# A decoder block on one core: the gated linear attention cut into chunks of 64 tokens with carried states, instead of whole tiles of 128

## The chip, the core and the metric

The kernel runs on one core of one Trainium2 chip. The metric is the device time of one execution in microseconds. The core has TensorE (matrix products into PSUM), VectorE (DVE in the rows), ScalarE (ACT), GpSimd (POOL), SyncE (SP, which here only issues DMAs) and 16 DMA engines.

## The reference, cut to what matters

All inputs and the output are float32. There are 256 tokens of width 1024. One block is computed: RMS norm, a projection to eight parts, a group of four heads of gated linear attention (GLA), a group of four heads of causal softmax attention (one block of 256 keys, so plain causal attention), a projection back with a residual, and a SwiGLU feed-forward of width 2816 with its own norm and residual; a last norm ends it. The change is in the GLA part alone:

```python
GLA_CHUNK = 64                       # dk = 64, dv = 128, four heads
log_a = jax.nn.log_sigmoid(g_low @ w_gate_up + b_gate) / 16.0
q = rs(q) * (dk ** -0.5); k = rs(k); v = rs(v)      # rs: into 4 chunks of 64 tokens
b = jnp.cumsum(rs(log_a), axis=3)                   # inside each chunk
b_last = b[:, :, :, -1:, :]
q_dec = q * jnp.exp(b)
k_inv = k * jnp.exp(-b)
a = jnp.where(causal, q_dec @ k_inv.T, 0.0)         # 64 x 64 for each chunk
o_intra = a @ v
k_to_end = k * jnp.exp(b_last - b)
u = k_to_end.T @ v                                  # 64 x 128 for each chunk
chunk_decay = jnp.exp(b_last)
s_prev = scan(lambda s, d, u: d * s + u)            # the state before each chunk
o_inter = q_dec @ s_prev
return o_intra + o_inter
```

## The kernel before

The program is written engine by engine, with semaphores. Two token tiles of 128 (`T = 2`) are processed. All large products are split: each float32 weight w is cast to a float32r part `w_hi` (ScalarE, line 782) and a remainder `w_lo` (VectorE, line 997, `split`), activations likewise (`aT_hi`, `aT_lo`), and `product` (lines 430 to 435) does three float32r matmuls of 128x128 by 128x512. Weights stream in units of 1 MB: 12 units for the projection in (six blocks of 512 columns: q and k of GLA, q, k and v of MoBA, v and the output gate of GLA), 4 for the projection out, then 33 for the feed-forward. SyncE loads a unit into one of three `raw` buffers once its last user's split is done; the split halves go into a ring of six.

TensorE's order is written out by hand. `in_unit(u)` runs the 24 matmuls of a unit, 12 for each token tile, and small attention steps are put between them: `midway[u]` after the first tile, `after[u]` behind the unit (lines 707 to 717): cumulate in unit 3, gla_transposed after 4, moba_transposed in 6 and 7, gla_scores after 6, moba_scores after 7, probs_transposed in 9, moba_outputs after 9, gla_updates in 10, then heads_transposed(0) and gla_outputs in 11. Next come four out_products of the MoBA heads, heads_transposed(1) before the last of them, four of the GLA heads, and the feed-forward. ScalarE's and VectorE's orders are written to match. The attention steps use plain float32 matmuls and the PSUM tensor `aux` (four banks of 512 columns), the block products `acc`.

In this kernel GLA does not work in chunks of 64: each tile of 128 tokens is one chunk. `cumulate` (lines 533 to 541) multiplies `log_a` by triangular matrices. `tri_mid` gives the sum relative to the middle of the tile (for q_mid and k_mid), `tri_rest` the sum from a token to the end of tile 0 (for k_end), `tri_cum` the sum from the start of tile 1 (for q_cum). Three exps follow on ScalarE (lines 839 to 841), four products on VectorE (lines 1086 to 1091), ten transposes on TensorE (`gla_transposed`) with copies into `qdT` (zero-padded, one plane for each head of a pair), `kiT` and `qcT`. `gla_scores` makes the 128x128 scores, which a copy under `gla_mask` takes. `gla_updates` (line 610) makes the one state, that of tile 0, for a pair of heads at once (128 rows, of which each head's half is kept), VectorE copies it (line 1156), and `gla_outputs` (lines 614 to 627) adds scores times values and, in tile 1, `qcT` times state.

Behind the states VectorE norms the MoBA heads (line 1140), which heads_transposed(0) waits for, and splits units 15 and 16; `consts_built` is GpSimd's signal that the triangles stand (line 396).

Of the kernel before, what the change touches and what calls it, by code (L numbers as in the profile page):

```python
# [30 lines left out]
MID = P // 2  # L31
# [50 lines left out]
def build_block(nc, x, positions, norm1_gain, w_in, w_gate_up, b_gate, gla_out_gain, moba_out_gain,  # L82
# [6 lines left out]
    with ExitStack() as ctx:  # L89
        def sb(name, shape, dt=f32):  # L90
            return ctx.enter_context(nc.sbuf_tensor(name, [P, *shape], dt))
# [18 lines left out]
        tri_mid = sb("tri_mid", [P])  # L110
        tri_cum = sb("tri_cum", [P])
        tri_rest = sb("tri_rest", [P])
        gla_mask = sb("gla_mask", [P])
# [23 lines left out]
        qcT = sb("qcT", [PAIRS, P])  # L137
        state = sb("state", [HEADS, DV])
# [26 lines left out]
        q_mid, k_mid = (reuse_c[:, 512 * i:512 * i + 512].rearrange("p (t n) -> p t n", t=T) for i in range(2))  # L165
        k_end, q_cum = (reuse_c[:, 1024 + QK * i:1024 + QK * (i + 1)] for i in range(2))
# [192 lines left out]
        def _(pool):  # L359
            n_seq = [0]  # L360

            def then(ins):

                n_seq[0] += 1
                ins.then_inc(pool_seq, 1)
                pool.wait_ge(pool_seq, n_seq[0])
# [10 lines left out]
            nc.gpsimd.memset(state[:, :, :], 0.0)  # L377
            nc.gpsimd.memset(tri_mid[:, :], 1.0 / TAU)
# [3 lines left out]
            nc.gpsimd.memset(causal[:, :], 0.0)  # L382
            then(nc.gpsimd.memset(minus_half[:, :], -0.5))
            for tri in (tri_mid[:, :], tri_cum[:, :], gla_mask[:, :]):
                nc.gpsimd.affine_select(out=tri, in_=tri, compare_op=ALU.is_ge, fill=0.0, base=0,
                                        pattern=[[1, P]], channel_multiplier=-1)
# [5 lines left out]

            nc.gpsimd.memset(tri_mid[0:MID, MID:P], 0.0)
            before_mid = tri_mid[0:MID, 0:MID]
            then(nc.gpsimd.memset(before_mid, -1.0 / TAU))
            nc.gpsimd.affine_select(out=before_mid, in_=before_mid, compare_op=ALU.is_ge, fill=0.0, base=-1,
                                    pattern=[[-1, MID]], channel_multiplier=1).then_inc(consts_built, 1)
# [31 lines left out]
        def _(pe):  # L429
# [89 lines left out]
            def transposes(bank, blocks):  # L519

                for n, src in enumerate(blocks):
                    last = nc.tensor.transpose(aux[:, bank, n * P:(n + 1) * P], src, ident[:, :])  # L522
                return last
# [9 lines left out]
            def cumulate():  # L533

                pe.wait_ge(log_a_ready, 1)
                pe.wait_ge(consts_built, 1)
                for t in range(T):
                    nc.tensor.matmul(aux[:, 2, t * QK:(t + 1) * QK], tri_mid[:, :], log_a[:, t, :], start=True, stop=True)
                for t, tri in enumerate((tri_rest, tri_cum)):
                    last = nc.tensor.matmul(aux[:, 3, t * QK:(t + 1) * QK], tri[:, :], log_a[:, t, :], start=True, stop=True)  # L540
                last.then_inc(cum_in_psum, 1)

            def gla_transposed():
                pe.wait_ge(gla_ops_ready, 3)
                for bank, src in ((1, q_mid), (2, k_mid)):
                    transposes(bank, [src[:, t, pair * P:(pair + 1) * P] for pair in range(PAIRS)
                                      for t in range(T)]).then_inc(glaT_in_psum, 1)
                transposes(0, [q_cum[:, pair * P:(pair + 1) * P] for pair in range(PAIRS)]).then_inc(glaT_in_psum, 1)

            def moba_transposed(which):  # L550
                pe.wait_ge(rotated, which + 1)
                if which == 0:
                    pe.wait_ge(glaT_by_act, 3)
                else:
                    pe.wait_ge(mT_by_act, 1)
                    pe.wait_ge(mT_by_dve, 1)
                for n, bank in enumerate((3, 0)):
                    transposes(bank, [m_rot[:, which, t, h, :] for h in (2 * n, 2 * n + 1)
                                      for t in range(T)]).then_inc(mT_in_psum, 1)
# [44 lines left out]
            def gla_updates():  # L604

                pe.wait_ge(block_ready, 10)
                pe.wait_ge(gla_ops_ready, 4)
                for pair in range(PAIRS):
                    cols = slice(pair * 2 * DV, (pair + 1) * 2 * DV)
                    last = nc.tensor.matmul(aux[:, 1, cols], k_end[:, pair * P:(pair + 1) * P], gv[:, 0, cols],  # L610
                                            start=True, stop=True)
                last.then_inc(update_in_psum, 1)

            def gla_outputs():


                pe.wait_ge(a_ready, 2)
                pe.wait_ge(states_ready, 2)
                for t in range(T):
                    for h in range(HEADS):  # L620
                        cols = slice(h * DV, (h + 1) * DV)
                        last = nc.tensor.matmul(aux[:, 1 + t, cols], a_gla[:, t, h, :], gv[:, t, cols],  # L622
                                                start=True, stop=t == 0)
                        if t:
                            last = nc.tensor.matmul(aux[:, 1 + t, cols], qcT[:, h // 2, :], state[:, h, :],
                                                    start=False, stop=True)
                    last.then_inc(gla_in_psum, 1)
# [135 lines left out]
        def _(act):  # L763
# [77 lines left out]
            nc.scalar.activation(reuse_c[:, 1024:1536], aux[:, 3, :], ACT.Exp).then_inc(cum_exp_ready, 1)  # L841
# [15 lines left out]
            act.wait_ge(glaT_in_psum, 3)  # L857
            nc.scalar.copy(qcT[:, :, :], aux[:, 0, 0:PAIRS * P].rearrange("p (a s) -> p a s", a=PAIRS)).then_inc(glaT_by_act, 1)
# [125 lines left out]
        def _(dve):  # L984
# [84 lines left out]
            def rotate(which):  # L1069
# [16 lines left out]
            nc.vector.scalar_tensor_tensor(out=q_mid, in0=gqk[:, :, 0:QK], scalar=float(DK) ** -0.5, in1=q_mid,  # L1086
                                           op0=ALU.mult, op1=ALU.mult).then_inc(gla_ops_ready, 1)
            nc.vector.tensor_tensor(k_mid, gqk[:, :, QK:2 * QK], k_mid, ALU.mult).then_inc(gla_ops_ready, 1)
            nc.vector.scalar_tensor_tensor(out=q_cum, in0=gqk[:, 1, 0:QK], scalar=float(DK) ** -0.5, in1=q_cum,
                                           op0=ALU.mult, op1=ALU.mult).then_inc(gla_ops_ready, 1)  # L1090
            nc.vector.tensor_tensor(k_end, gqk[:, 0, QK:2 * QK], k_end, ALU.mult).then_inc(gla_ops_ready, 1)
# [60 lines left out]
            for par in range(2):  # L1152
                rows = slice(par * DK, (par + 1) * DK)
                own = (aux[rows, 1, :], state[rows, :, :].rearrange("p h v -> p (h v)"))
                src, dst = (v.rearrange("p (a e v) -> p a e v", a=PAIRS, e=2)[:, :, par, :] for v in own)
                nc.vector.tensor_copy(dst, src).then_inc(states_ready, 1)
# [128 lines left out]
```

## Time and profile before

| | |
|---|---|
| three runs | 314.54 us median (314.29 to 314.65) |
| the profiled execution | 314.29 us, its span 312.3 us, granted clock 0.997 |
| TensorE (PE) busy | 301.4 us, 97%, 1424 matmul records |
| weight loads (PEld) | 251.2 us, 80% |
| VectorE | 178.9 us, 57% |
| ScalarE | 153.7 us, 49% |
| GpSimd | 21.9 us, 7% |
| DMA | 54.45 MB, mean 174 GB/s |

The span is from the first to the last instruction of the profiled execution. Busy shares are of the span. The end of a matmul record is modelled and overlaps the next one, so distances between matmuls are better read in the chain of waits, which follows the work that ended last in order of time and gives each piece the time that it adds.

### The profile page before, as it was taken

To read this page: it belongs to the slowest core of one execution; us is meant where nothing else is said; L and a number is where in the kernel's file an instruction comes from. 1 tells how busy PE (TensorE), PEld (TensorE's weight loads), DVE (VectorE), ACT (ScalarE), POOL (GpSimd) and SP (SyncE) were. 2 spreads that over 40 slices of the span, in tenths; PEclk is the share of its full clock that TensorE was granted. 3 is DMA by queue.
4 is the path that set the end of the run, shared out by engine and by line. 5 is a ranking of instruction groups with operands and counts; after the bars stand their busy time and mean duration, and the time that the engine had idled before them with its cause. 6 is when DMAs were issued, how large, how long until landed. Compare 5 with 4: busy or idle time off the path is not lost.

```text
span 312.3 us, 3865 instructions
## 1 busy us (share of the span) xinstructions
PE 301.4 (97%) x1424; PEld 251.2 (80%) x1424; DVE 178.9 (57%) x199; ACT 153.7 (49%) x185; POOL 21.9 (7%) x44
## 2 busy tenths in 40 slices
PE   5899999999999999999999999999999999999992
PEld 5787888888888888888888888888888888888881
DVE  0888979986686247645371809082635536280434
ACT  2978897568553437361533526070807152443124
POOL 7130100000202001500000000000000000000002
PEclk9999999999999999999999999999999999999998
DMA  7986386537744303928374564729090918330003
GB/s 224 367 277 244 118 295 206 192 134 270 253 148 139 134 0 82 309 81 283 123 242 163 184 220 137 266 72 331 18 376 9 326 77 274 129 134 0 0 2 135
DMA packets 36449, 54.45 MB, mean 174 GB/s; under 512 B 2834, under 2 KB 25540, under 8 KB 36436
## 3 DMA queue, kind: packets, MB, share of 16 engines
q1 hardware_dynamic: 36356, 54.24, 51.1%
q0 software_dynamic: 64, 0.03, 0.3%
q8 instruction: 8, 0.13, 0.2%
q14 instruction: 5, 0.04, 0.0%
q10 hardware_dynamic: 16, 0.00, 0.0%
HBM read 53.23 MB, written 1.05 MB: 174 GB/s over the span
## 4 chain that ended last, share of the span: by engine, by line
PE 94%; DMA 2%; DVE 1%; ACT 1%; issue 0%; SPq 0%; POOLq 0%; POOL 0%; DVEq 0%
PE acc L433 16%; PE acc L435 15%; PE acc L434 15%; PE aux L435 13%; PE aux L433 13%; PE aux L434 13%; PE aux L522 4%; DMA raw<-in_w_in 2%; PE aux L600 1%; DVE x_sb L1188 1%; PE aux L622 1%; PE aux L582 1%; PE aux L568 1%; DVE reuse_e L1246 0%; ACT reuse_e L974 0%
## 5 line engine op out<-in xcount | busy, mean ns | idle before, releaser
L997 DVE TENSOR_TENSOR w_lo<-raw,w_hi 128x2048 fp32r<-128x2048 f32 x48 | 107.9, 2287 | 15.2 <-ACT w_hi L782 15.2
L782 ACT CAST w_hi<-raw 128x2048 fp32r<-128x2048 f32 x48 | 89.7, 1912 | 6.5 <-PE acc L435 4.6
L433 PE MATMUL aux<-w_hi,aT_hi 128*128 128x512 f32 x176 | 69.7, 396 | 0.0
L435 PE MATMUL aux<-w_hi,aT_lo 128*128 128x512 f32 x176 | 68.8, 391 | 0.0
L434 PE MATMUL aux<-w_lo,aT_hi 128*128 128x512 f32 x176 | 68.5, 389 | 0.0
L433 PE MATMUL acc<-w_hi,aT_hi 128*128 128x512 f32 x136 | 54.9, 403 | 1.1 <-DVE w_lo L1013 1.1
L435 PE MATMUL acc<-w_hi,aT_lo 128*128 128x512 f32 x136 | 53.1, 391 | 0.0
L434 PE MATMUL acc<-w_lo,aT_hi 128*128 128x512 f32 x136 | 53.0, 390 | 0.0
L1220 DVE TENSOR_TENSOR pT_lo<-aux,pT_hi 128x512 fp32r<-128x512 f32 x10 | 6.9, 692 | 70.6 <-ACT pT_hi L943 70.6
L943 ACT CAST pT_hi<-aux 128x512 fp32r<-128x512 f32 x10 | 5.9, 587 | 76.5 <-PE aux L522 76.5
L435 PEld LDWEIGHTS aux<-w_hi,aT_lo 128*128 128x128 f32 x176 | 33.0, 188 | 7.1
L434 PEld LDWEIGHTS aux<-w_lo,aT_hi 128*128 128x128 f32 x176 | 33.1, 188 | 6.6
L433 PEld LDWEIGHTS aux<-w_hi,aT_hi 128*128 128x128 f32 x176 | 33.0, 188 | 6.5
L433 PE MATMUL acc<-w_hi,pT_hi 128*128 128x512 f32 x80 | 31.2, 390 | 0.0
L435 PE MATMUL acc<-w_hi,pT_lo 128*128 128x512 f32 x80 | 31.1, 389 | 0.0
L434 PE MATMUL acc<-w_lo,pT_hi 128*128 128x512 f32 x80 | 31.1, 389 | 0.0
L433 PEld LDWEIGHTS acc<-w_hi,aT_hi 128*128 128x128 f32 x136 | 25.6, 188 | 6.6 <-issue 1.6
L435 PEld LDWEIGHTS acc<-w_hi,aT_lo 128*128 128x128 f32 x136 | 25.5, 188 | 5.5
L434 PEld LDWEIGHTS acc<-w_lo,aT_hi 128*128 128x128 f32 x136 | 25.6, 188 | 4.9
L930 ACT ACTIVATE reuse_c<-aux,rstd 128x256 f32<-128x256 f32 x22 | 10.4, 473 | 26.3 <-PE aux L435 26.2
L434 PEld LDWEIGHTS acc<-w_lo,pT_hi 128*128 128x128 f32 x80 | 15.0, 188 | 3.1
L435 PEld LDWEIGHTS acc<-w_hi,pT_lo 128*128 128x128 f32 x80 | 15.0, 188 | 3.1
(170 smaller groups left out, 237.4 us busy)
## 6 DMA issues: line engine op xcount, KB each, us to landing
raw<-in_w_in SPq DMA_DIRECT2D x24, 512.0 KB, 4.9
raw<-in_w_ffn_gate SPq DMA_DIRECT2D x22, 512.0 KB, 4.4
raw<-in_w_ffn_up SPq DMA_DIRECT2D x22, 512.0 KB, 5.5
raw<-in_w_ffn_down SPq DMA_DIRECT2D x22, 512.0 KB, 5.8
raw<-in_w_out SPq DMA_DIRECT2D x8, 512.0 KB, 4.0
x_sb<-in_x SPq DMA_DIRECT2D x2, 512.0 KB, 3.8
out<-reuse_e SPq DMA_DIRECT2D x4, 256.0 KB, 2.4
reuse_a<-in_final_norm_gain SPq DMA_DIRECT2D x1, 512.0 KB, 4.7
```

What stands on the lines that cost most here:

```text
L433: nc.tensor.matmul(dst, left_hi[:, k, tok], right_hi, start=first, stop=False)
L434: nc.tensor.matmul(dst, left_hi[:, k, tok], right_lo, start=False, stop=False)
L435: return nc.tensor.matmul(dst, left_lo[:, k, tok], right_hi, start=False, stop=last)
L522: last = nc.tensor.transpose(aux[:, bank, n * P:(n + 1) * P], src, ident[:, :])
L568: last = nc.tensor.matmul(aux[:, bank, pair * SEQ:(pair + 1) * SEQ], kiT[:, pair, tok], qdT[:, pair, :, tok], start=True, stop=True)
L582: last = nc.tensor.matmul(aux[:, 2 + h // 2, (h % 2) * SEQ:(h % 2 + 1) * SEQ], mT[:, 0, h, P:SEQ], mT[:, 1, h, :], start=True, stop=True)
L600: last = nc.tensor.matmul(aux[:, bank, h * DV:(h + 1) * DV], probT[:, t + k, h, :], mv[:, k, h * DV:(h + 1) * DV], start=k == 0, stop=k == t)
L782: nc.scalar.copy(w_hi[:, slot % RING, :], raw[:, slot % RAW, :]).then_inc(hi_ready, 1)
L930: nc.scalar.activation(silu_g[:, t, :], aux[:, GATE_UP_BANKS[parity][t], 0:FF], ACT.Silu, scale=rstd[:, 1, t:t + 1]).then_inc(silu_ready, 1)
L943: nc.scalar.copy(dst, aux[:, 1, :].rearrange("p (k s) -> p k s", k=2)).then_inc(hiddenT_hi_ready, 1)
L997: nc.vector.tensor_tensor(w_lo[:, slot % RING, :], raw[:, slot % RAW, :], w_hi[:, slot % RING, :].bitcast(f32), ALU.subtract).then_inc(lo_ ...
L1220: nc.vector.tensor_tensor(lo, aux[:, 1, :].rearrange("p (k s) -> p k s", k=2), hi.bitcast(f32), ALU.subtract).then_inc(hiddenT_lo_ready, 1)
```

## The change

GLA now works in chunks of 64, as the reference does.

- `tri_mid` goes; `tri_cum` and `tri_rest` become block-diagonal in 64s, and so does `gla_mask`. A matrix `chunk_ind` of 128x2 (1/16 in the rows of the first and of the second half) is new.
- `cumulate` still has four matmuls of 128x128 by 128x256, and four more with `log_a` (128x128) on the left and `chunk_ind` (two columns) on the right, which give the sum of each chunk. ScalarE makes `decay` of them, an exp of 128x8.
- q_cum and qcT go, with two transposes and a copy; k_end covers both tiles.
- `gla_updates` makes the states' updates of chunks 0 to 2: 12 matmuls whose left side is 64 tokens by 64 key columns.
- VectorE copies the first update and adds the others to the decayed state before them, four operations in two dependent steps.
- `gla_outputs` adds for each head, to scores times values, one (tile 0) or two (tile 1) matmuls that read `qdT` for 64 tokens and write 64 PSUM partitions.

```diff
-            nc.gpsimd.memset(state[:, :, :], 0.0)
-            nc.gpsimd.memset(tri_mid[:, :], 1.0 / TAU)
+            nc.gpsimd.memset(chunk_ind[:, :], 0.0)
...
-            nc.gpsimd.memset(tri_mid[0:MID, MID:P], 0.0)
-            before_mid = tri_mid[0:MID, 0:MID]
-            then(nc.gpsimd.memset(before_mid, -1.0 / TAU))
-            nc.gpsimd.affine_select(out=before_mid, in_=before_mid, compare_op=ALU.is_ge, fill=0.0, base=-1,
-                                    pattern=[[-1, MID]], channel_multiplier=1).then_inc(consts_built, 1)
+            nc.gpsimd.memset(tri_cum[0:CHUNK, CHUNK:P], 0.0)
+            nc.gpsimd.memset(gla_mask[0:CHUNK, CHUNK:P], 0.0)
+            nc.gpsimd.memset(tri_rest[CHUNK:P, 0:CHUNK], 0.0)
+            nc.gpsimd.memset(chunk_ind[0:CHUNK, 0:1], 1.0 / TAU)
+            nc.gpsimd.memset(chunk_ind[CHUNK:P, 1:2], 1.0 / TAU).then_inc(consts_built, 1)
...
                 for t in range(T):
-                    nc.tensor.matmul(aux[:, 2, t * QK:(t + 1) * QK], tri_mid[:, :], log_a[:, t, :], start=True, stop=True)
-                for t, tri in enumerate((tri_rest, tri_cum)):
-                    last = nc.tensor.matmul(aux[:, 3, t * QK:(t + 1) * QK], tri[:, :], log_a[:, t, :], start=True, stop=True)
+                    nc.tensor.matmul(aux[:, 2, t * QK:(t + 1) * QK], tri_cum[:, :], log_a[:, t, :], start=True, stop=True)
+                    nc.tensor.matmul(aux[:, 3, t * QK:(t + 1) * QK], tri_rest[:, :], log_a[:, t, :], start=True, stop=True)
+                    for pair in range(PAIRS):
+                        c = pair * CHUNKS + 2 * t
+                        last = nc.tensor.matmul(aux[:, 0, c:c + 2], log_a[:, t, pair * P:(pair + 1) * P],
+                                                chunk_ind[:, :], start=True, stop=True)
...
-                pe.wait_ge(gla_ops_ready, 3)
-                for bank, src in ((1, q_mid), (2, k_mid)):
+                pe.wait_ge(gla_ops_ready, 2)
+                for bank, src in ((1, q_dec), (2, k_inv)):
...
-                transposes(0, [q_cum[:, pair * P:(pair + 1) * P] for pair in range(PAIRS)]).then_inc(glaT_in_psum, 1)
...
-                if which == 0:
-                    pe.wait_ge(glaT_by_act, 3)
-                else:
+                if which == 1:
...
-                pe.wait_ge(gla_ops_ready, 4)
-                for pair in range(PAIRS):
-                    cols = slice(pair * 2 * DV, (pair + 1) * 2 * DV)
-                    last = nc.tensor.matmul(aux[:, 1, cols], k_end[:, pair * P:(pair + 1) * P], gv[:, 0, cols],
-                                            start=True, stop=True)
+                pe.wait_ge(gla_ops_ready, 3)
+                for c in range(CHUNKS - 1):
+                    t, rows = c // 2, slice((c % 2) * CHUNK, (c % 2 + 1) * CHUNK)
+                    for h in range(HEADS):
+                        pair, half = h // 2, slice((h % 2) * DK, (h % 2 + 1) * DK)
+                        col = (c // 2) * PAIRS * DV + pair * DV
+                        last = nc.tensor.matmul(aux[half, 1 + c % 2, col:col + DV],
+                                                k_end[rows, t, h * DK:(h + 1) * DK], gv[rows, t, h * DV:(h + 1) * DV],
+                                                start=True, stop=True)
...
-                        last = nc.tensor.matmul(aux[:, 1 + t, cols], a_gla[:, t, h, :], gv[:, t, cols],
-                                                start=True, stop=t == 0)
-                        if t:
-                            last = nc.tensor.matmul(aux[:, 1 + t, cols], qcT[:, h // 2, :], state[:, h, :],
-                                                    start=False, stop=True)
+                        nc.tensor.matmul(aux[:, 1 + t, cols], a_gla[:, t, h, :], gv[:, t, cols], start=True, stop=True)
+                        for c in range(max(2 * t, 1), 2 * t + 2):
+                            rows = slice((c % 2) * CHUNK, (c % 2 + 1) * CHUNK)
+                            last = nc.tensor.matmul(aux[rows, 1 + t, cols],
+                                                    qdT[:, pair, par, c * CHUNK:(c + 1) * CHUNK],
+                                                    state[:, c - 1, pair, :], start=False, stop=True,
+                                                    skip_group_check=True)
...
-            nc.scalar.activation(reuse_c[:, 1024:1536], aux[:, 3, :], ACT.Exp).then_inc(cum_exp_ready, 1)
+            nc.scalar.activation(reuse_c[:, 1024:1536], aux[:, 3, :], ACT.Exp)
+            nc.scalar.activation(decay[:, :, :], aux[:, 0, 0:PAIRS * CHUNKS].rearrange("p (a c) -> p a c", a=PAIRS),
+                                 ACT.Exp).then_inc(cum_exp_ready, 1)
...
-            act.wait_ge(glaT_in_psum, 3)
-            nc.scalar.copy(qcT[:, :, :], aux[:, 0, 0:PAIRS * P].rearrange("p (a s) -> p a s", a=PAIRS)).then_inc(glaT_by_act, 1)
...
-            nc.vector.scalar_tensor_tensor(out=q_cum, in0=gqk[:, 1, 0:QK], scalar=float(DK) ** -0.5, in1=q_cum,
-                                           op0=ALU.mult, op1=ALU.mult).then_inc(gla_ops_ready, 1)
-            nc.vector.tensor_tensor(k_end, gqk[:, 0, QK:2 * QK], k_end, ALU.mult).then_inc(gla_ops_ready, 1)
+            nc.vector.tensor_tensor(k_end, gqk[:, :, QK:2 * QK], k_end, ALU.mult).then_inc(gla_ops_ready, 1)
...
-            for par in range(2):
-                rows = slice(par * DK, (par + 1) * DK)
-                own = (aux[rows, 1, :], state[rows, :, :].rearrange("p h v -> p (h v)"))
-                src, dst = (v.rearrange("p (a e v) -> p a e v", a=PAIRS, e=2)[:, :, par, :] for v in own)
-                nc.vector.tensor_copy(dst, src).then_inc(states_ready, 1)
+            def update(c):
+                col = (c // 2) * PAIRS * DV
+                return aux[:, 1 + c % 2, col:col + PAIRS * DV].rearrange("p (a v) -> p a v", a=PAIRS)
+
+            then(nc.vector.tensor_copy(state[:, 0, :, :], update(0)))
+            for c in range(1, CHUNKS - 1):
+                for pair in range(PAIRS):
+                    last = nc.vector.scalar_tensor_tensor(out=state[:, c, pair, :], in0=state[:, c - 1, pair, :],
+                                                          scalar=decay[:, pair, c:c + 1], in1=update(c)[:, pair, :],
+                                                          op0=ALU.mult, op1=ALU.add)
+                if c < CHUNKS - 2:
+                    then(last)
+            last.then_inc(states_ready, 1)
```

## Rows read from the trace of the kernel before

**Rows 1.** The page: busy time of each engine, TensorE's granted clock in 40 slices.
```profile
PE 301.4 (97%) x1424; PEld 251.2 (80%) x1424; DVE 178.9 (57%) x199; ACT 153.7 (49%) x185; POOL 21.9 (7%) x44
PEclk9999999999999999999999999999999999999998
```
**Rows 2.** The page: the chain that ended last, by engine.
```profile
PE 94%; DMA 2%; DVE 1%; ACT 1%; issue 0%; SPq 0%; POOLq 0%; POOL 0%; DVEq 0%
```
**Rows 3.** The waits of TensorE: us in total, times, longest.
```profile
PE acc L449 <- POOL ident L372: 3.6, 1, 3.6
PE acc L433 <- DVE w_lo L1013: 1.1, 1, 1.1
```
**Rows 4.** Busy time by window; then TensorE's clock, DMA share, GB/s.
```profile
105.00:300.00 195.00, 195.00 (x892) 161.31 (x890) 94.19 (x86) 80.00 (x86) 5.52 (x4) 1.00 0.46 157
```
**Rows 5.** Instructions by line and shape: records, busy us, mean ns.
```profile
L610 PE MATMUL aux<-gv,reuse_c 128*128 128x256 f32 x4 | 1.0, 378 | 0.0
```
**Rows 6.** The chain at moba_outputs: start us, us it adds, what.
```profile
78.45 2.68 PE aux L600 x24
```
**Rows 7.** The chain at cumulate.
```profile
32.61 0.86 PE aux L538 x4
33.48 0.86 PE aux L540 x4
34.34 0.24 PE acc L433
```
**Rows 8.** The chain at gla_transposed.
```profile
42.57 1.09 PE aux L522 x10
43.66 0.23 PE acc L433
```
**Rows 9.** The chain at gla_updates.
```profile
83.89 0.86 PE aux L610 x4
84.75 0.23 PE acc L433
```
**Rows 10.** The chain at heads_transposed(0) and gla_outputs.
```profile
90.22 0.87 PE aux L522 x8
91.09 1.12 PE aux L622 x10
...
93.77 0.23 PE acc L433
```
**Rows 11.** The chain at the logits.
```profile
23.17 1.06 PE aux L529 x4
24.22 0.43 PE acc L433
```
**Rows 12.** The chain at the transpose of gain rows.
```profile
17.26 0.15 PE acc L483
17.42 0.02 issue
17.44 0.47 PE acc L433
```
**Rows 13.** Timelines of ScalarE and GpSimd: start us, us, instruction.
```profile
46.68 0.37 ACT L858 COPY qcT<-aux 128x256 f32<-128x256 f32 x1
7.58 0.23 POOL L396 TENSOR_SCALAR_AFFINE_SELECT tri_mid<-tri_mid 64x64 f32<-64x64 f32 x1
```
**Rows 14.** VectorE: one shape of L1001 by line, then its timeline.
```profile
L1001 DVE SCALAR_TENSOR_TENSOR aT_lo<-aux,gains,aT_hi 128x128 fp32r<-128x128 f32 x16 | 4.4, 343 | 1.6 <-ACT aT_hi L919 1.6
...
38.26 0.42 DVE L1089 SCALAR_TENSOR_TENSOR reuse_c<-reuse_a,reuse_c 128x256 f32<-128x256 f32 x1
...
84.79 0.88 DVE L1156 COPY state<-aux 64x256 f32<-64x256 f32 x2 [1.50 <-PE aux L610]
85.70 1.29 DVE L1140 TENSOR_TENSOR reuse_d<-aux,rstd_h 128x512 f32<-128x512 f32 x2
...
89.54 2.29 DVE L997 TENSOR_TENSOR w_lo<-raw,w_hi 128x2048 fp32r<-128x2048 f32 x1 [0.35 <-ACT w_hi L782]
```

More of the change, by code:

```diff
@@ L30 @@
 PAIRS = HEADS // 2
-MID = P // 2
+CHUNK = 64
+CHUNKS = SEQ // CHUNK
 RANK = 16
@@ L109, in build_block @@
         ident = sb("ident", [P])
-        tri_mid = sb("tri_mid", [P])
         tri_cum = sb("tri_cum", [P])
         tri_rest = sb("tri_rest", [P])
+        chunk_ind = sb("chunk_ind", [2])
         gla_mask = sb("gla_mask", [P])
@@ L136, in build_block @@
         kiT = sb("kiT", [PAIRS, SEQ])
-        qcT = sb("qcT", [PAIRS, P])
-        state = sb("state", [HEADS, DV])
+        decay = sb("decay", [PAIRS, CHUNKS])
+        state = sb("state", [CHUNKS - 1, PAIRS, DV])
         row_max = sb("row_max", [2 * HEADS])
@@ L164, in build_block @@
         a_gla = reuse_b[:, :].rearrange("p (t h s) -> p t h s", t=T, h=HEADS)
-        q_mid, k_mid = (reuse_c[:, 512 * i:512 * i + 512].rearrange("p (t n) -> p t n", t=T) for i in range(2))
-        k_end, q_cum = (reuse_c[:, 1024 + QK * i:1024 + QK * (i + 1)] for i in range(2))
+        q_dec, k_inv, k_end = (reuse_c[:, 512 * i:512 * i + 512].rearrange("p (t n) -> p t n", t=T)
+                               for i in range(3))
         squares = reuse_c[:, 0:1024]
@@ L382, in _ @@
             nc.gpsimd.memset(causal[:, :], 0.0)
+            nc.gpsimd.memset(chunk_ind[:, :], 0.0)
             then(nc.gpsimd.memset(minus_half[:, :], -0.5))
-            for tri in (tri_mid[:, :], tri_cum[:, :], gla_mask[:, :]):
+            for tri in (tri_cum[:, :], gla_mask[:, :]):
                 nc.gpsimd.affine_select(out=tri, in_=tri, compare_op=ALU.is_ge, fill=0.0, base=0,
@@ L617, in gla_outputs @@
                 pe.wait_ge(a_ready, 2)
-                pe.wait_ge(states_ready, 2)
+                pe.wait_ge(states_ready, 1)
                 for t in range(T):
                     for h in range(HEADS):
+                        pair, par = h // 2, h % 2
                         cols = slice(h * DV, (h + 1) * DV)
-                        last = nc.tensor.matmul(aux[:, 1 + t, cols], a_gla[:, t, h, :], gv[:, t, cols],
-                                                start=True, stop=t == 0)
-                        if t:
-                            last = nc.tensor.matmul(aux[:, 1 + t, cols], qcT[:, h // 2, :], state[:, h, :],
-                                                    start=False, stop=True)
+                        nc.tensor.matmul(aux[:, 1 + t, cols], a_gla[:, t, h, :], gv[:, t, cols], start=True, stop=True)
[5 more added lines that the diff above has]
+                                                    skip_group_check=True)
                     last.then_inc(gla_in_psum, 1)
@@ L1085, in _ @@
             dve.wait_ge(block_ready, 2)
-            nc.vector.scalar_tensor_tensor(out=q_mid, in0=gqk[:, :, 0:QK], scalar=float(DK) ** -0.5, in1=q_mid,
+            nc.vector.scalar_tensor_tensor(out=q_dec, in0=gqk[:, :, 0:QK], scalar=float(DK) ** -0.5, in1=q_dec,
                                            op0=ALU.mult, op1=ALU.mult).then_inc(gla_ops_ready, 1)
-            nc.vector.tensor_tensor(k_mid, gqk[:, :, QK:2 * QK], k_mid, ALU.mult).then_inc(gla_ops_ready, 1)
-            nc.vector.scalar_tensor_tensor(out=q_cum, in0=gqk[:, 1, 0:QK], scalar=float(DK) ** -0.5, in1=q_cum,
-                                           op0=ALU.mult, op1=ALU.mult).then_inc(gla_ops_ready, 1)
-            nc.vector.tensor_tensor(k_end, gqk[:, 0, QK:2 * QK], k_end, ALU.mult).then_inc(gla_ops_ready, 1)
+            nc.vector.tensor_tensor(k_inv, gqk[:, :, QK:2 * QK], k_inv, ALU.mult).then_inc(gla_ops_ready, 1)
+            nc.vector.tensor_tensor(k_end, gqk[:, :, QK:2 * QK], k_end, ALU.mult).then_inc(gla_ops_ready, 1)
             split(6)
```

## The prediction

> **What bounds the kernel now.** Start with the page's totals [rows 1]: TensorE's busy time is 301.4 of 312.3 us (97%), with the next engine, VectorE, at 57%, and the granted clock is 9 tenths or more in every slice but the last. The profiled execution itself took 314.29 us, so 2.0 us lie around its span; it is the fastest of three, whose median (314.54) is 0.25 us higher. A busy share can hide stalls, so the chain of waits comes next [rows 2]: 94% of what ended last is TensorE, in its own products. The list of TensorE's waits [rows 3] has two entries, 3.6 and 1.1 us, and both are in the start-up (the identity, and the first split of the first unit). After that the chain never leaves TensorE until the tail: between 105 and 300 us it is busy for 195.00 of 195.00 us at clock 1.00, while the DMA share is 0.46 [rows 4]. So whatever TensorE gains or loses in the attention stages (32 to 95 us) moves the end by as much, there being neither a gap that would absorb it nor a transfer that is late afterwards; what the other engines gain is worth nothing.
>
> **The unit of price.** A float32 product is recorded as two passes, each with its own weight load: the two instructions of L610 are four records [rows 5]. In the chain, 24 passes of 128 columns take 2.68 us, 0.1117 each [rows 6], and four passes of 256 columns 0.86 us, 0.216 each [rows 9]. A transpose is one pass: eight take 0.87 us, 0.109 each [rows 10]. A main product (512 columns) takes 0.23.
>
> **cumulate.** The four 128x256 products stay (two different triangles, same shapes; 1.72 us, no loss on either side, as the 0.24 us product behind them shows [rows 7]). Added are four products with a 128x128 left side and only 2 columns on the right: eight passes. No row has such a pass. Below, it could cost the 0.03 us that the single 10-column pass has beyond the stall that it stands in (priced below) [rows 12]: 0.24 us in all. Above, it costs what a 128-column pass with the same load costs, 0.109: 0.87 us. I take the upper end, since of the full-array passes in the rows, all with a load of 128 columns, none is below 0.109. **+0.87**, bounds +0.24 and (at the 0.1117 of a two-pass product) +0.89.
>
> **gla_transposed.** Two of ten transposes go: 2 x 0.109 [rows 8]. **-0.22**.
>
> **gla_updates.** Before: two products, four passes of 256 columns, 0.86 us [rows 9]. After: 3 chunks x 4 heads = 12 products of 64 rows by 64 columns on the left and 128 on the right, 24 passes. At the price of a full-array pass of 128 columns: 24 x 0.1117 = 2.68. **+1.82**. A lower bound is a quarter of that, if time followed the used part of the array: 0.67, so -0.19.
>
> **gla_outputs.** Before: 8 + 4 products, 24 passes, 91.09 to 93.77 = 2.68 us [rows 10]. After: 8 unchanged ones, and 1 + 2 chunks x 4 heads = 12 products with 64 columns on the left (rows 0 to 63 or 64 to 127 of PSUM): 40 passes x 0.1117 = 4.47. **+1.79**; if a half-width pass cost half, +0.45.
>
> **Changes of shape on the array.** The trace has two places where a product of few rows stands between full ones. Logits (32 rows, four passes of 256): 1.06 us, and 0.43 for the next main product [rows 11], where cumulate's four such passes take 0.86 and the one behind them 0.24 [rows 7]: 0.20 + 0.19 = 0.39 us too much. The transpose of gain rows (10 rows, 10 columns, one pass): 0.15 + 0.02 + 0.47, where a main product takes 0.23 [rows 12]: 0.41, of which 0.03 is the pass. So one excursion costs 0.38 to 0.39 us whatever is in it, half on the way in and half on the way out. Same-shape sequences show nothing of it (transposes to main product 0.23 [rows 8], L610 to main product 0.23 [rows 9]). The new kernel makes one excursion in gla_updates (twelve 64x64 products in a row) and, in gla_outputs, one for each head and tile: full product, then one (t = 0) or two (t = 1) 64-column products, then full again, 8 excursions. 9 x 0.39 = **+3.51**. Both rows are of fewer rows; that fewer columns do the same is not shown, so the bounds are 0.39 x 0 = 0 and 9 x 0.41 = 3.7. I take 0.39, the only rows on small shapes. The Trainium skill (TensorEngine Tiling (Array Packing), Key Properties) says that changing the tiling mode, not just the tile, drains the engine, and it counts 128x64 and 64x64 as modes like 32x128. By that rule the sum has 3.51 for this term, without it nothing; the trace agrees for 32x128.
>
> **The other engines.** ScalarE loses the copy of 128x256 to qcT, 0.37 [rows 13], and gets an exp of 128x8, which can't cost more. VectorE loses q_cum (0.42), k_end grows from 256 to 512 columns (0.42 to 0.65, half of the two tiles of L1140) [rows 14]: -0.19. gla_transposed now waits for two operands, not three, and moba_transposed(0) no longer for the third copy; neither was a wait of TensorE [rows 3], so nothing is won. GpSimd builds the constants with fewer instructions; they were ready at 7.8 us [rows 13] and are needed at 32.6, a cover of 24 us. The one chain that grows is the state: instead of two copies (0.88 us) a copy of 256 columns (0.42) and four scaled sums of 128x128 out of PSUM (0.34 each [rows 14]) one after the other, with two extra handshakes, some 1.95 us. It starts when the updates end: 84.75 + 0.65 + 1.82 + 0.20 = 87.4, so the states are there at about 89.4 and the two normed tiles behind them on VectorE (L1140, 1.29) at 90.7. TensorE wants the tiles at 90.22 + 0.65 + 2.2 = 93.1 and the states 0.87 later: 2.4 and 4.6 us to spare. Queued behind on VectorE are the splits of units 15 and 16, 2.3 us each: the second is done at 95.3 instead of 91.8 [rows 14]. TensorE needs unit 15 only after the rest of unit 11 (2.7 us) and four out_products of 2.7 us behind gla_outputs, which is 107 by the old trace and later in the new one. All is hidden; without the cover the price would be 1.1 us. Behind gla_outputs the squares and norms of the GLA heads move with TensorE, and so does the work that TensorE does meanwhile.
>
> **Sum.** 0.87 - 0.22 + 1.82 + 1.79 + 3.51 = +7.77 us, all on the path: 314.29 + 7.77 = 322.06, 322.1 us (2.5% slower). Against the median of the runs it would be 322.3. Within this case 321.4 to 322.3 (2-column passes at 0.03; excursions at 0.41), or 321.1 to 322.6 with 0.25 us for the difference between execution and median.
>
> **Rivals.**
> (a) Neighbouring small products on different parts of the array run side by side. In gla_updates heads alternate between PSUM halves, in gla_outputs chunks 2 and 3 do. If a product's first pass runs beside the second of the one before it, 12 products take 13 passes (1.45 us, not 2.68) and four pairs save one pass each (0.45): -1.68, 320.4 us. Against: every small product of this trace uses one part only, so no row shows two at once. The Trainium skill (same page, Key Properties) says that different tiles can execute loads and matmuls in parallel; whether two-pass float32 products do is what the run would tell.
> (b) 64-column products do not make the array stop, only those with few rows do. Then 8 excursions are not paid (-3.12): 318.9; with (a) too, 317.3. For: both rows that show the stall differ in rows, not in columns. Against: nothing but the likeness of the two cuts.
> (c) Not slower: a small product costs by the part of the array that it uses, with no stop. gla_updates at a quarter (0.67 against 0.86), the half-width passes of gla_outputs at half, 2-column passes at 0.03: 0.24 - 0.22 - 0.19 + 0.45 = +0.28, 314.6 us. It decides if the price per pass falls to 0.056 or below. Against it: L529 uses a quarter of the rows and its passes are no cheaper than full ones.
> (d) More than the sum: 0.39 is per excursion from long products; from short ones the engine may stall longer (at 0.6 us each, +1.9), or the granted clock falls in the sparser stretch of 7.5 us around gla_outputs. Against the clock: no slice around the two excursions of before shows a fall [rows 1]. 324 us.
>
> **How the numbers follow.** Forecast 0.38, (a) 0.28, (b) alone 0.14 and with (a) 0.08, (c) 0.04, (d) 0.08. The range 317.8 to 323.0 leaves out (b) with (a), (c) and (d), 0.20. A change of 0.2% (0.6 us) is about what a measurement of this kernel can tell. All but (c) are above it, and (c) is within it but for a hundredth: slower 0.96, within 0.2% 0.03, faster 0.01.
>
> **What would show it.** In the profile after: PSUM products of gla_updates from first to last near 2.7 us, and 1.4 if (a) holds (pairs with starts closer than 0.1 us); in gla_outputs 7.5 us from first to last pass, with gaps of 0.2 us at each full-to-half change, or 4.5 without them (b); eight 2-column passes in 0.9 us; TensorE's list of waits still with its two start-up entries. I am wrong in kind if a wait for the states or for unit 15 stands in that list, if the granted clock drops near 95 us, or if TensorE's stretch from 32 to 105 us grows by less than 3 us.

## The result, and where the time went

The changed kernel takes 319.37 us (median of 4 runs, 319.04 to 319.88), the kernel before 314.42 us: 1.0161 times as long, 95% interval 1.0147 to 1.0174. In a later group of runs the same pair gave 1.0137 (1.0123 to 1.0152). So it is 4.3 to 5.0 us slower. The forecast was 322.1 us, 7.8 us slower; the range, 317.8 to 323.0, held the time.

The page of the changed kernel reads like that of before [rows 1, 2]: TensorE busy 97% of the span, its chain 94%, granted clock at 9 tenths or more in all slices but the last.

```profile
span 317.4 us, 3950 instructions
PE 306.4 (97%) x1466; PEld 253.7 (80%) x1466; DVE 179.4 (57%) x201; ACT 153.4 (48%) x185; POOL 21.2 (7%) x44
PEclk9999999999999999999999999999999999999998
PE 94%; DMA 2%; DVE 1%; ACT 1%; issue 0%; SPq 0%; POOLq 0%; POOL 0%; DVEq 0%
```

TensorE's list of waits still has the two start-up entries [rows 3] and nothing else:

```profile
PE acc L449 <- POOL ident L373: 3.6, 1, 3.6
PE acc L433 <- DVE w_lo L1020: 1.1, 1, 1.1
```

So the difference is work and stalls on TensorE itself. The chain of waits gives it stage by stage (start us, us it adds, what). First cumulate, which answers to [rows 7]; L542 are the 2-column products:

```profile
33.17 0.43 PE aux L538 x2
33.60 0.43 PE aux L539 x2
34.03 0.34 PE aux L542 x4
34.38 0.54 PE aux L538 x2
34.91 0.43 PE aux L539 x2
35.34 0.34 PE aux L542 x4
35.69 0.35 PE acc L433
```

Added up with the main product behind them, that is 2.86 us where before it was 0.86 + 0.86 + 0.24 = 1.96: +0.90. The small passes leave a debt of 0.11 us to the next large product (0.54 for 0.43, 0.35 for 0.24). In the timelines the weight load of L539 starts 0.21 us before its product, and that of the L538 behind the small passes only 0.03 us before (34.207 and 34.235): it had not been made ahead.

gla_transposed is 0.87 for 8 [rows 8: 1.09 for 10], -0.22. Then gla_updates, which answers to [rows 9]:

```profile
85.10 1.02 PE aux L613 x24
86.12 0.43 PE acc L433
```

1.02 + 0.43 against 0.86 + 0.23: only +0.36, although there are 24 passes instead of 4. And gla_outputs, which answers to [rows 10]; L627 is scores times values, L630 the 64-column products:

```profile
92.71 0.22 PE aux L627 x2
92.93 0.36 PE aux L630 x2
93.29 0.42 PE aux L627 x2
...
96.06 0.37 PE aux L630 x4
96.42 0.42 PE aux L627 x2
...
98.42 0.37 PE aux L630 x4
98.79 0.43 PE acc L433
```

98.79 - 92.71 = 6.08, and the main product behind has 0.43 instead of 0.23: 6.28 against 2.68, +3.60. What to see: L627 takes 0.22 where it follows its like and 0.42 behind an L630, two products of 64 columns (x4) take no longer than one (x2), and each change of shape costs.

Sum: 0.90 - 0.22 + 0.36 + 3.60 = +4.64 us. What the two spans differ by beyond that lies ahead of it: the first main product starts at 10.30 instead of 9.66 us, as the first weights take 7.08 instead of 6.44 us to land, and at the logits 0.55 us of it are left (23.72 against 23.17 [rows 11]). Together that is 5.2 us, where the spans differ by 5.1.

### The profile page after: what moved, and what is told of

It reads as the page before. It is cut to its first block, busy times and chain, and to the rows that moved or that the text cites. A ratio compares the mean times of both kernels' runs of the same rounds, so it can differ in the third digit from the quotient of the medians.

```text
span 317.4 us, 3950 instructions
## 1 busy us (share of the span) xinstructions
PE 306.4 (97%) x1466; PEld 253.7 (80%) x1466; DVE 179.4 (57%) x201; ACT 153.4 (48%) x185; POOL 21.2 (7%) x44
## 4 chain that ended last, share of the span: by engine, by line
PE 94%; DMA 2%; DVE 1%; ACT 1%; issue 0%; SPq 0%; POOLq 0%; POOL 0%; DVEq 0%
PE acc L433 15%; PE acc L435 15%; PE acc L434 15%; PE aux L435 13%; PE aux L433 13%; PE aux L434 13%; PE aux L522 4%; DMA raw<-in_w_in 2%; PE aux L627 1%; PE aux L630 1%; PE aux L600 1%; DVE x_sb L1201 1%; PE aux L582 1%; PE aux L568 1%; DVE reuse_e L1259 0%; ACT reuse_e L981 0%
## 5 line engine op out<-in xcount | busy, mean ns | idle before, releaser
L433 PEld LDWEIGHTS acc<-w_hi,pT_hi 128*128 128x128 f32 x80 | 15.0, 188 | 3.1
```

The costliest lines, as they stand in the source:

```text
L433: nc.tensor.matmul(dst, left_hi[:, k, tok], right_hi, start=first, stop=False)
```

## The experiments

Theory A, formed from these rows: a product that uses part of the array takes as long as a full one, but products on different parts lie side by side; a change between full and part shape stalls TensorE, 0.34 to 0.39 us for in and out together. Theory B: half-width products are dear in themselves. Theory C: gla_outputs pays for the number of products. Spans and chains are of one profiled execution each; the ratios are against the kernel before, run on the same chip in between.

**Two excursions instead of eight (grouped_2).**

```diff
                 for t in range(T):
                     for h in range(HEADS):
-                        nc.tensor.matmul(aux[:, 1 + t, cols], a_gla[:, t, h, :], gv[:, t, cols], start=True, stop=True)
+                        nc.tensor.matmul(aux[:, 1 + t, h * DV:(h + 1) * DV], a_gla[:, t, h, :],
+                                         gv[:, t, h * DV:(h + 1) * DV], start=h == 0, stop=True, skip_group_check=True)
+                    for h in range(HEADS):
                         for c in range(max(2 * t, 1), 2 * t + 2):
...
```

> The changed kernel, with gla_outputs reordered: in each token tile the four full products (scores times values) first, then the four or eight 64-column products. Same products, 2 excursions to half width instead of 8. Theory A (a stall at each change between full and part shape, 0.34 to 0.39 us an excursion, and quarters of the array that work side by side): the stretch from the first scores product to the next main product falls from 6.28 us to 16 full passes (1.79) + 8 half passes in tile 0 (0.89) + 8 pairs in tile 1 (0.89) + 2 x 0.35 = 4.3 us, the kernel 2.0 us faster than the changed one (317.4). Theory B (a half-width product is itself dearer, 0.56 us for its first two passes, wherever it stands): no change, within 0.3 us of 319.4.

317.63 us, ratio 1.0089 (1.0062 to 1.0117). The chain of this kernel (L625 full, L630 half width):

```profile
92.83 0.89 PE aux L625 x8
93.72 1.02 PE aux L630 x8
94.74 1.09 PE aux L625 x8
95.83 1.02 PE aux L630 x16
96.85 0.43 PE acc L433
```

4.02 + 0.20 = 4.22 us, 4.3 expected. The same products as in the changed kernel, 2.06 us cheaper in the trace; by the ratios it is 1.5 to 2.3 us (1.0089 against the changed kernel's 1.0137 and 1.0161). Theory B falls. Eight half-width passes on one half of the array (tile 0, only PSUM rows 64 to 127) and sixteen on both (tile 1) take the same 1.02 us: with two halves in use the second is free.

**One excursion (grouped_1).**

> The changed kernel, all eight full products of gla_outputs first (both tiles), then all twelve 64-column products: 1 excursion. Theory A, with each quarter or half of the array taking its own products without waiting for the others' order: the half with PSUM rows 64 to 127 has 8 products, 16 passes, 1.79 us, the other half's 4 lie beside them; 1.79 + 1.79 + 0.35 = 3.9 us instead of 6.28, 2.35 us faster than the changed kernel (317.0). If only neighbours in program order could overlap, the same, since they alternate. Theory B: 319.4.

317.39 us median of 7 runs (316.41 to 319.46), ratio 1.0069 (1.0032 to 1.0107). The stretch in the chain:

```profile
95.19 1.79 PE aux L625 x16
96.98 1.89 PE aux L631 x24
98.87 0.43 PE acc L433
```

3.68 + 0.20 = 3.88 us, 3.9 expected, 2.40 less than in the changed kernel. Now 24 passes take the time of 16: the half with 8 products sets it, and the other half's four lie beside them. The runs of this kernel are spread over 3 us, so the times add little to the trace here. The profiled one, 319.46, lost time at the start: the first weights took 7.93 us to land, TensorE waited 2.1 us, and the granted clock was 1.00 from 10 to 11 us and 0.56 from 11 to 13 us. From its busy times by window, and from the timeline of its start (start us, duration):

```profile
11.00:13.00 2.00, 1.85 (x5) 1.50 (x6) 2.00 (x6) 2.00 (x6) 0.00 (x0) 0.56 1.05 383
```

```profile
11.15 0.68 PE L433 MATMUL acc<-w_hi,aT_hi 128*128 128x512 f32 x1 [2.12 <-DVE w_lo L1021]
11.63 0.63 PE L434 MATMUL acc<-w_lo,aT_hi 128*128 128x512 f32 x1
```

Main products start 0.43 us apart at the lower level (1.2 GHz), eight of them, instead of 0.23: 1.6 us.

**Full width (full_width).** The state products take all 128 tokens and write all PSUM rows, so each state is added to the tokens of both chunks of the tile, and the output is another: the kernel leaves out the separation of the two chunks. It is there for its time alone.

```diff
-                            last = nc.tensor.matmul(aux[rows, 1 + t, cols],
-                                                    qdT[:, pair, par, c * CHUNK:(c + 1) * CHUNK],
+                            last = nc.tensor.matmul(aux[:, 1 + t, cols],
+                                                    qdT[:, pair, par, t * P:(t + 1) * P],
...
```

> The changed kernel, with the 12 products of gla_outputs that use 64 tokens on the left taking all 128 tokens of the tile instead and writing all 128 PSUM rows; this adds each state to the tokens of both chunks, so the GLA part of the output is another. Same number of products and passes, no change of shape. Theory A: 40 passes x 0.1117 = 4.47 us instead of 6.28, 1.8 us faster than the changed kernel (317.6), though each of these products does twice the work. Theory C (what the changed kernel pays in gla_outputs is the number of products and their waits, not their shape): within 0.3 us of 319.4.

317.63 us, ratio 1.0088 (1.0063 to 1.0114). Of its chain:

```profile
92.73 0.22 PE aux L627 x2
92.96 0.22 PE aux L629 x2
...
96.53 0.22 PE aux L627 x2
96.75 0.45 PE aux L629 x4
```

4.47 us, as expected: 40 passes, none of them late. Twice the arithmetic in these twelve products is 1.8 us cheaper than the exact half. Theory C falls too: the number of products is the same. A correct kernel of this form would need zeros in place of the other chunk's tokens; that one was not run.

**The order inside gla_updates (tile_order).**

```diff
-                for c in range(CHUNKS - 1):
-                    for h in range(HEADS):
+                for t, c, h in [(c // 2, c, h) for c0 in (1, 0) for par in range(2)
+                                for c in range(c0, CHUNKS - 1, 2) for h in (par, par + 2)]:
```

> The changed kernel, with the twelve 64x64 products of gla_updates in another order: by the quarter of the array that they use (2, 2, 4 and 4 in a row) instead of alternating. If the quarters only overlap where neighbours in program order use different ones, the 24 passes go nearly one behind the other: 2.7 us or near instead of 1.02, the kernel 1.6 us slower than the changed one (321.0). If each quarter has its own order of work and looks ahead, as the four starts within 33 ns suggest, the longest quarter sets the time as before (8 passes, 0.9 us): within 0.2 us of the changed kernel.

319.83 us (319.76 to 320.04), ratio 1.0155 (1.0132 to 1.0178), against 319.37 and 319.21 us of the changed kernel. The stretch:

```profile
85.09 1.53 PE aux L613 x24
```

1.53 us, neither 1.02 nor 2.7: both statements missed. The starts of the passes, read from the two traces, in us:

```
changed    85.035 .041 .061 .068 | .195 .201 .221 .228 | .304 ... | .850 .856
tile_order 85.017 .030 .044      | .177 .190 .204      | .286 ... | .531 .537 ... 86.135 86.244 86.353
```

In the changed kernel passes start in groups of four, 6 to 20 ns apart, and the groups follow in 0.11 us; once the two quarters of chunk 1 have done their two products each, in pairs. In the other order three quarters start together, and the fourth only 0.52 us later. So the quarters do work independently of program order, over some distance. The trace of grouped_1 shows the same limit: there four products in a row use one half of the array, and the fifth is the first for the other half. It starts at 97.402, 0.49 us after the first and 6 ns after the third of the four (97.396). In tile_order too four products in a row use one quarter before the fourth quarter's first, and that one (.537) starts 6 ns after the third of them (.531). Both look as if products were handed out in program order, and a part of the array held about two ahead; an estimate from these two places, no run varied it.

**One part alone (before_halves).** The kernel before, with its four state products cut in two halves.

```diff
-                            last = nc.tensor.matmul(aux[:, 1 + t, cols], qcT[:, h // 2, :], state[:, h, :], ...)
+                            for half in (slice(0, MID), slice(MID, P)):
+                                last = nc.tensor.matmul(aux[half, 1 + t, cols], qcT[:, h // 2, half], state[:, h, :], ...)
```

> The kernel before, with one part of the change alone: in gla_outputs each of the four qcT products is cut into two of 64 columns that write PSUM rows 0 to 63 and 64 to 127. Theory A: 4 excursions at 0.34 us, the two halves side by side at the price of one: +1.4 us (the stretch 2.68 -> 4.05 with its exit). If instead the products did not overlap, +1.4 + 0.9 = 2.3; if the stall belonged only to the changed kernel's other edits, +0.9 or less.

316.06 us, ratio 1.0038 (1.0024 to 1.0053), +1.2 us. The chain:

```profile
91.14 1.12 PE aux L622 x10
92.25 0.37 PE aux L626 x4
92.62 0.42 PE aux L622 x2
...
94.62 0.37 PE aux L626 x4
94.99 0.43 PE acc L433
```

94.99 - 91.14 + 0.43 = 4.28 against 2.68 + 0.23 = 2.91 [rows 10]: +1.37, the expected 1.4. The same cost appears in a kernel that has nothing else of the change, 0.34 us for each of four excursions.

**128 columns instead of 2 (wide_ind).**

> The changed kernel, with chunk_ind 128 columns wide (126 of them zero), so that each of the eight 2-column passes streams 128 columns. If the load of the 128x128 left side sets the price of such a pass (starts 112 ns apart in the changed kernel), nothing changes: four passes 0.34 to 0.45 us before the next product, the whole within 0.1 us of the changed kernel. If a small pass has a fixed cost and the stream comes on top, +0.05 us for each pass, 0.4 us in all or more.

319.10 us, ratio 1.0127 (1.0112 to 1.0142), where the changed kernel in the same group has 1.0137. In its chain four such passes add 0.45 and the product behind them nothing:

```profile
33.98 0.45 PE aux L542 x4
34.43 0.43 PE aux L538 x2
34.86 0.43 PE aux L539 x2
35.29 0.45 PE aux L542 x4
35.74 0.23 PE acc L433
```

2.85 us from the first product to past the main one, 2.86 in the changed kernel. Streaming 64 times as many columns is free. That it is the load and not the pass shows in the changed kernel's trace: the loads of its 2-column passes start 0.11 us apart, each pass 0.03 us behind its load, and the first two passes, the first of which had its load made ahead, start 0.028 us apart (33.872 and 33.900).

**The changed kernel once more (after_again).**

> The changed kernel once more, beside the others of this group. Its distance from the kernel before should be 4.6 to 5.3 us: 0.90 - 0.22 + 0.36 + 3.60 = 4.64 from the stretches of the two traces, and up to 0.6 for when the first weights land, if that difference (6.44 against 7.08 us) belongs to the kernels and not to the execution. All the kernels made from the changed one showed 7.0 us or more so far; if this one and before_halves and no_excursions show the same landing, it belongs to neither.

319.21 us (319.04 to 319.36), ratio 1.0137 (1.0123 to 1.0152), +4.35 us by the medians. Its first main product starts at 9.70 us. In the profiles of the kernel before and of the four made from it, it starts at 9.59 to 10.56, in the changed one's and in those of the other five made from it at 10.23 to 11.15. So the changed kernel can start as early; whether it does so as often, these few executions do not settle. Of the 0.60 us that it starts earlier than in the changed kernel's other profile, less than half is left a few us later: the product behind the gain rows, which waits for the split of unit 1, starts at 17.72 us (before 17.44, changed 17.99). The two measured distances, 4.95 and 4.35, lie on both sides of the 4.64 of the traces.

**The excursions of the kernel before taken out (no_excursions).**

```diff
-                    last = nc.tensor.matmul(aux[...], lowT[0:2 * RANK, t * P:(t + 1) * P], w_up[0:2 * RANK, :], ...)
+                    last = nc.tensor.matmul(aux[...], lowT[:, t * P:(t + 1) * P], w_up[:, :], ...)
...
-                nc.tensor.transpose(acc[:, 3, 0:GAIN_ROWS - KC], other_rows[0:GAIN_ROWS - KC, :],
-                                    ident[0:GAIN_ROWS - KC, 0:GAIN_ROWS - KC])
+                nc.tensor.transpose(acc[:, 3, 0:P], other_rows, ident[:, :])
```

> The kernel before, with its own two excursions taken out: the logits product uses all 128 rows (lowT copied whole, w_up zero below row 32) and the transpose of the gain rows all 128 rows and columns (rows 10 to 127 zero). More arithmetic, the same results. Theory A (the stall is paid at a change of shape, whatever is in between): the logits' stretch falls from 1.06 + 0.43 to 0.86 + 0.24 us, the gain transpose's from 0.15 + 0.02 + 0.47 to about 0.11 + 0.24, in all 0.39 + 0.3 = 0.7 us, so 0.2% faster than before. Theory B (small products are slow wherever they stand) expects the same here and does not tell it apart; that the changes bring nothing would speak against both. The later start of the gain rows' DMAs (SyncE waits for the zeros, ready at about 4 us) should be hidden.

314.34 us, ratio 0.9992 (0.9977 to 1.0006): no difference from before that the runs can tell, where 0.2% was expected. The chain at the logits answers to [rows 11], and ahead of unit 1 it has this:

```profile
15.23 2.30 DVE w_lo L1003
...
17.67 0.47 PE acc L439
...
23.38 0.86 PE aux L535 x4
24.24 0.24 PE acc L439
```

The logits do what was expected (0.86 + 0.24 instead of 1.06 + 0.43, with four times the rows), 0.39 us. The gain transpose's 0.3 us are not there in this execution: the product behind it waited for the split of unit 1, starting 0.15 us after the end of that (17.53 and 17.67). It did so in the kernel before as well (17.29 and 17.44): there the stall and that wait lay over each other, and taking one away saves nothing.

**A step of the kernel before on halves of the array (scores_by_rows).**

```diff
-                        last = nc.tensor.matmul(aux[:, bank, pair * SEQ:(pair + 1) * SEQ], kiT[:, pair, tok],
-                                                qdT[:, pair, :, tok], start=True, stop=True)
+                        for par in range(2):
+                            rows = slice(par * DK, (par + 1) * DK)
+                            last = nc.tensor.matmul(aux[:, 1 + par, (t * PAIRS + pair) * P:(t * PAIRS + pair + 1) * P],
+                                                    kiT[rows, pair, tok], qdT[rows, pair, par, tok], start=True, stop=True)
...
```

> The kernel before, with one step turned into part-array products as gla_updates of the changed kernel is: gla_scores takes each head's 64 rows alone (8 products of 64 rows by 128 columns on the left, 128 on the right, 16 passes) instead of a pair with zeros between (4 products, 8 passes of 256 columns, 1.73 us). The heads of a pair use the upper and lower half of the array's rows and write different PSUM banks. If row halves work side by side as the quarters of gla_updates did: 8 x 0.11 + 0.35 to 0.40 for the one excursion = 1.25 us, 0.5 us faster than before (0.15%). If row halves do not overlap: 16 x 0.11 + 0.4 = 2.2 us, 0.45 us slower. The granted rule under test: part-array products pay when many stand in one excursion, and lose when each has its own, as in the changed kernel's gla_outputs.

VectorE's masked copies of the scores change with it (still two, by head of the pair instead of by tile). 314.04 us (12 runs) against 314.80 (23 runs) of the kernel before, ratio 0.9982 (0.9971 to 0.9992): faster than both kernels. The step in the chain of the kernel before:

```profile
55.48 1.73 PE aux L568 x8
57.21 0.23 PE acc L433
```

and in this one's:

```profile
55.74 1.09 PE aux L570 x16
56.84 0.43 PE acc L433
```

1.52 against 1.96, -0.44 us, 0.5 expected. The two row halves start 6 ns apart, sixteen passes in the time of eight, for one excursion.

**Both (combined).**

> Both edits to the kernel before: its own two excursions taken out (0.39 us at the logits by the trace of no_excursions, and 0.3 us at the gain rows where the main product behind it does not wait for its split anyway) and gla_scores by row halves (0.5 us). Together 0.9 to 1.2 us faster than before, 0.3 to 0.4%. If the earlier run's 0.5 us was only the spread between executions, 0.5 us or less.

313.73 us, ratio 0.9975 (0.9960 to 0.9990), 0.8 to 1.1 us faster than before, the lowest median here; the interval overlaps that of scores_by_rows alone. Its chain has both steps (0.86 + 0.24 at the logits, 1.09 + 0.43 at the scores), and nothing gained at the gain rows: the full-size transpose adds 0.11 us, and the product behind it 0.43, starting again 0.15 us after the end of the split (18.08 and 18.23).

## Why the prediction came out as it did

- **The bound.** Right: TensorE's list of waits is unchanged, its whole surplus is in the span.
- **cumulate.** Right in size: 0.90 for 0.87. The reason given (the load of 128 columns) is borne out by wide_ind together with the starts of loads and passes; the lower bound, 0.03 us a pass, is what such a pass takes where its load permits.
- **gla_transposed.** Right, -0.22.
- **gla_updates.** The term +1.82 + 0.39 = 2.21 was mis-sized; it measured +0.36. The step that failed is the price of a 64x64 pass as a full-array pass, one behind the other. Four quarters work side by side; the longest has 8 passes, 8 x 0.1117 = 0.89, and with one excursion of 0.33 that is the 1.22 us found (1.02 + 0.20). Rival (a) named the mechanism and had it too small, 13 pass times where 8 were found: it let a product overlap only with the one before it. The trace shows starts of four products within 33 ns.
- **gla_outputs, passes.** +1.79 was mis-sized as well: the second half-width product of tile 1 costs nothing, so 32 pass times, not 40, which is 0.89 less. Rival (a) had 0.45.
- **Changes of shape.** The mechanism was right, and so was the step from few rows to few columns, against rival (b): (6.28 - 32 x 0.1117) / 8 = 0.34 us for each excursion of gla_outputs, before_halves 1.37 / 4 = 0.34, forecast 0.39. The 0.05 less is on the way in, and goes with the columns on the left, not with the length of the products before: L613 comes from a main product, L630 from short ones, both have 64 columns on the left and lose 0.13 to 0.14 us, while the logits (128 columns) lose 0.20. By an estimate that is the load: in grouped_1 the first two loads of 64 columns start 0.055 us apart, loads of 128 columns 0.11. What TensorE does in the rest of the stall no run shows. The 8 excursions are 2.7 us, more than half of the slowdown; grouped_2 shows it by taking six of them away, full_width by taking all. The Trainium skill (TensorEngine Tiling (Array Packing), Key Properties) says that a change of tiling mode drains the engine and a change of tile does not: L613 goes through four tiles in one excursion and pays once, in agreement.
- **The gain rows.** The forecast's second row for the stall [rows 12] was read too high: its 0.47 holds a wait for the split of unit 1. Where the split is done earlier, as in the changed kernel and before_halves, the two pieces are 0.15 + 0.43, so 0.35 and not 0.41 too much. The 0.39 itself came from the logits and stands.
- **The states.** Right: hidden. VectorE's timeline below: the copy and the four scaled sums took 1.71 us, from 86.17 to 87.88 (1.95 forecast), the normed tiles were done at 89.1 and TensorE came for them at 91.83.

```profile
86.17 0.42 DVE L1161 COPY state<-aux 128x256 f32<-128x256 f32 x1 [1.65 <-PE aux L613]
86.63 1.25 DVE L1164 SCALAR_TENSOR_TENSOR state<-state,decay,aux 128x128 f32<-128x128 f32 x4
87.80 1.28 DVE L1145 TENSOR_TENSOR reuse_d<-aux,rstd_h 128x512 f32<-128x512 f32 x2
```

- **The sum.** 7.77 forecast, 4.64 by the traces: 1.85 too much in gla_updates, 1.31 in gla_outputs (0.89 for the pairs, 0.42 for 8 x 0.05), 0.03 too little in cumulate. What came true is rival (a) with the forecast's excursions, in a stronger form than (a) had it. That the range held the time is owed to its reach down over (a) and (b); the forecast's own inner bounds, 321.1 to 322.6 (its terms give 321.2 to 322.5), did not hold it, and the forecast change is 1.6 to 1.8 times the measured one. The time of (b), 318.9, is nearer to the measured one by chance: it leaves out the excursions, which are there, and keeps the serial passes, which are not. The sign, the stalls and the bound were read rightly from rows of before; the overlap had no row there, and the forecast priced it at nothing.

## What to carry to other kernels

Count the changes of shape on TensorE, not the arithmetic: where it is the bound, a part-array product between full ones cost 0.34 to 0.39 us here, and padding it to full width (the logits of no_excursions; full_width shows the time alone) or gathering such products in one place (grouped_2) takes the stalls away, or most of them. Gathered, they pay: four quarters or two halves work side by side, as scores_by_rows shows in a kernel that had padded with zeros. When a term has no row, and parts of an engine could work at once, price both ends with the longest part's own queue, not with neighbours in program order.

## What the runs showed of the hardware

- A stall for a change of shape shows for fewer rows, for fewer columns and for both: 0.31 to 0.40 us in and out, for one product or for twelve (0.31 is grouped_1: 3.88 - 32 x 0.1117). The way out is 0.20 in all; the way in is 0.13 to 0.14 before products with 64 columns on the left (L613, L630; 0.10 in grouped_1, whose 16 passes were 0.109 us apart and are counted at 0.1117) and 0.20 before those with 128 (the logits, L570).
- Parts of the array run products independently of program order: starts 6 to 20 ns apart for quarters, 6 ns for row halves and for column halves. The limit that two traces show: behind four products in a row for one part, the next part's first product starts with the third of them (6 ns after it in tile_order and in grouped_1).
- Float32 passes with a 128-column load follow each other in 0.11 us, with 2 columns of stream as with 128; it is the loads that are 0.11 us apart.
- When the first weights land varies between executions (the first main product starts at 9.59 to 11.15 us), and in the latest one (grouped_1) TensorE's granted clock, 1.00 from 10 to 11 us, was at 0.56 from 11 to 13 us, after its wait of 2.1 us: main products 0.43 us apart, the lower level of 1.2 GHz.
